# Two gated merges: branch products of chunk pairs two to seven as seven quarter products

**Profiler page.** The page is one execution under the profiler, slowest core; times in us unless marked ns, Lnnn a source line. Parts: engine busy times, 40 slices in busy tenths (PEclk is TensorE's granted clock), DMA queues, the critical chain, the costliest instruction groups (busy, mean ns, idle before and its releaser), DMA issues. The chain is left out here.

```text
span 2805.3 us, 44443 instructions
## 1 busy us (share of the span) xinstructions
PE 2702.1 (96%) x18774; PEld 2284.3 (81%) x18774; DVE 1439.1 (51%) x2809; ACT 516.5 (18%) x1101; POOL 0.2 (0%) x4
## 2 busy tenths in 40 slices
PE   8999999999999999999999999999998999998887
PEld 8998799999988999898988998888897555544443
DVE  7778777687554875544435657466433211111112
ACT  1001410010043100213010012344301211111111
POOL 0000000000000000000000000000000000000000
PEclk9999999999999999999999999999999999999999
DMA  7644145455353543445644443555466899999997
GB/s 234 216 148 168 56 156 177 140 181 180 121 136 134 167 162 136 119 116 141 170 150 150 150 136 93 158 155 152 112 153 242 374 426 428 427 428 426 427 429 329
DMA packets 371440, 589.15 MB, mean 210 GB/s; under 512 B 17328, under 2 KB 328912, under 8 KB 349136
## 3 DMA queue, kind: packets, MB, share of 16 engines
q1 hardware_dynamic: 366480, 582.21, 59.0%
q10 hardware_dynamic: 4800, 4.63, 0.6%
HBM read 585.72 MB, written 1.08 MB: 209 GB/s over the span
## 5 line engine op out<-in xcount | busy, mean ns | idle before, releaser
L843 PE MATMUL bank<-xh,ring 128*128 128x128 f32 x2112 | 267.4, 277 | 3.9 <-DVE xh L426 3.9
L843 PEld LDWEIGHTS bank<-xh,ring 128*128 128x128 f32 x2112 | 252.7, 194 | 4.9 <-DMA ring<-in_ffn_w_in 2.7
L3709 DVE TENSOR_TENSOR wk<-bank,wk 128x256 f32<-128x256 f32 x43 | 26.1, 608 | 434.4 <-PE bank L3534 434.4
L1163 PE MATMUL bank<-big,ring 128*128 128x128 f32 x1320 | 159.7, 275 | 0.0
L1163 PEld LDWEIGHTS bank<-big,ring 128*128 128x128 f32 x1320 | 153.5, 192 | 0.1
L732 PE MATMUL bank<-xh,ring 128*128 128x256 f32 x704 | 152.3, 379 | 0.0
L732 PEld LDWEIGHTS bank<-xh,ring 128*128 128x128 f32 x704 | 133.8, 190 | 18.2
L2274 PE MATMUL bank<-big,ring 128*128 128x256 f32 x640 | 141.2, 379 | 1.5 <-ACT big L2864 1.0
L2274 PEld LDWEIGHTS bank<-big,ring 128*128 128x128 f32 x640 | 120.4, 190 | 17.6 <-ACT big L2864 1.2
L3555 PE MATMUL bank<-ring,wk 128*64 128x512 f32 x464 | 105.9, 598 | 15.0 <-ACT wk L3620 15.0
L2753 PE MATMUL bank<-hT,ring 128*128 128x256 f32 x512 | 115.5, 382 | 0.0
(11 more groups left out here) (505 smaller groups left out, 4707.8 us busy)
## 6 DMA issues: line engine op xcount, KB each, us to landing
ring<-in_ffn_w_in SPq DMA_DIRECT2D x88, 1024.0 KB
ring<-in_w_expert_down SPq DMA_DIRECT2D x29, 2048.0 KB
ring<-in_w_in SPq DMA_DIRECT2D x96, 512.0 KB
ring<-in_ffn_w_out SPq DMA_DIRECT2D x40, 1024.0 KB
ext<-in_w_expert_gate SPq DMA_DIRECT2D x15, 2048.0 KB, 34.7
big<-in_w_expert_up SPq DMA_DIRECT2D x15, 2048.0 KB, 36.2
ring<-in_w_expert_gate SPq DMA_DIRECT2D x14, 2048.0 KB
ring<-in_w_expert_up SPq DMA_DIRECT2D x14, 2048.0 KB
```

The lines of the kernel that those rows point to most:

```text
L843: last = nc.tensor.matmul(k.bank[:, 2 * (n % 4) + p // 4, (p % 4) * P:(p % 4 + 1) * P], a[:, c, m * P:(m + 1) * P], b[:, c, :], start=c == ...
L1163: last = k.nc.tensor.matmul(k.bank[:, self.BANK[p], m * P:(m + 1) * P], a[:, i, m * P:(m + 1) * P], b[:, i, :], start=j + i + m == 0, stop ...
L3709: chain(v.tensor_tensor(by_row, up, gate, ALU.mult), self.hid_ready)
```

**Starting point.**

| what | value |
|---|---|
| median of 3 runs | 2806.73 us (2805.33 to 2809.2) |
| the profiled execution | 2807.46 us, span 2805.3 us |
| TensorE matmul busy | 2702.1 us (96%) |
| VectorE busy | 1439.1 us (51%) |
| ScalarE busy | 516.5 us (18%) |
| granted TensorE clock, mean | 0.993 of full speed |
| DMA, mean over the span | 210 GB/s |
| DMA, last quarter of the span | about 427 GB/s |

**Computes.**

```python
# second block: y_a and y_b are 256 x 1024, the gates come from a 1024-deep product
gates = jax.nn.sigmoid(proj[..., OFF_GATE:] + b_gate[l])
y_a = y_a.transpose(0, 2, 1, 3).reshape(B, S, MLA_HEADS * MLA_V) @ w_o_mla[l]
y_b = y_b.transpose(0, 2, 1, 3).reshape(B, S, MOBA_HEADS * MOBA_HD) @ w_o_moba[l]
x = x + (g_a * y_a + g_b * y_b) @ w_out[l]

# third block: att is 256 x 1024, ssd is 256 x 2048
merged = (jax.nn.sigmoid(gate_a) * (att @ w_branch_attn[l])
          + jax.nn.sigmoid(gate_s) * (ssd @ w_branch_ssd[l]))
x = x + merged @ w_out[l]
```

**Change tried.** Chunks 2 to 7 are taken in pairs. For each pair, branch a's product (two output chunks by two halves of the depth, times two halves of the depth by two halves of the tokens) is made as seven products of quarters, and so is branch b's. The gate products stay as they were. TensorE's order in a pair is gates of the even chunk, gates of the odd chunk, branch a of both, branch b of both. VectorE makes four sums of weights for each branch and pair, four sums of activations for each branch once for each merge, and four sums of products for each branch and pair. Chunks 0 and 1 keep their branch products over 256 tokens. In the third block's merge the weights of branch b for both chunks of a pair become one ring unit, so a pair has three units where it had four. TensorE waits for sums of products instead of merged chunks.

```diff
-        self.TOTAL = {"gate_ready": 2 * KC, "hid_done": KC, "turns": 1, **dict.fromkeys(("combined", "p1_taken", "scaled"), KC - self.c0)}
-        self.order = [(c, u) for c in range(KC) for u in range(self.per)]
+        self.sevens = [("g", c) for c in range(self.c0, 2)]
+        for p in range(1, KC // 2):
+            self.sevens += [("g", 2 * p), ("g", 2 * p + 1), ("a", p), ("b", p)]
+        self.by_pe = [x for x in self.sevens if x[0] == "g" and x[1] >= 2 or x[0] == "a" and self.per == 1]
+        self.TOTAL = {"gate_ready": 2 * KC, "hid_done": KC, "turns": 2, "up_ready": len(self.by_pe),
+                      **dict.fromkeys(("combined", "p1_taken", "scaled"), len(self.sevens))}
+        self.order = [(c, 0) for c in range(KC)]
         if self.per == 2:
-            self.order[0:4] = [(0, 0), (1, 0), (0, 1), (1, 1)]
+            self.order = [(0, 0), (1, 0), (0, 1), (1, 1)]
+            for c in range(2, KC, 2):
+                self.order += [(c, 0), (c + 1, 0), (c, 1)]
...
+    def place(self):
+
+        k = self.k
+
+        def pieces(ap, at, n, size):
+            return [ap[:, at + m * size:at + (m + 1) * size] for m in range(n)]
+
+        hr = k.hR.rearrange("p c n -> p (c n)")
+        if self.per == 1:
+            self.sums_at = {"a": pieces(k.ext, 0, 3, 512), "b": pieces(k.ext, 1536, 3, 512)}
+            self.turn_at = {"a": pieces(k.more, 0, 3, 512), "b": pieces(k.more, 1536, 3, 512)}
+            self.out_at = {"a": k.more[:, 3072:3072 + 7 * P], "b": k.ext[:, 3072:3072 + 7 * P]}
+        else:
+            a = CONST["mask_lt"][0]
+            self.sums_at = {"a": [hr[:, 1536:2048], k.wk[:, 8448:8960], k.ext[:, 3072:3584]], "b": pieces(k.more, 0, 3, 1024)}
+            self.turn_at = {"a": pieces(hr, 0, 3, 512), "b": [k.more[:, 3072:4096], *pieces(k.con, a, 2, 1024)]}
+            self.out_at = {"a": k.late[:, 0:7 * P], "b": k.late[:, 7 * P:14 * P]}
...
-        return [[ga, gb, a, b]] if self.per == 1 else [[ga, gb, a], [b]]
+        return [[ga, gb, a, b]] if self.per == 1 else [[ga, gb, a], [b] if c < 2 else [b, (1, self.yb, self.wb, (c + 1) * P)]]
...
-        return self.k.slot(self.slot_of(j), n * KC * P, chunks, P)
+        return self.k.slot(self.slot_of(j), n * chunks * P, chunks, P)
...
     def banks_left(self, pe):
-        pe.wait_ge(self.merged, self.at(self.merged, KC - 1))
+        pe.wait_ge(self.summed, self.nth(self.summed, "a", KC // 2 - 1))
...
-    def quarter(self, c, half, second):
-        return self.view(self.first(c), second, KC)[:, 4 * half:4 * half + 4, :]
+    def quarter(self, kind, n, half, second):
+
+        m = self.chunks(kind)
+        if kind == "g":
+            v = self.view(self.first(n), second, KC)
+        elif kind == "a" or self.per == 1:
+            v = self.view(self.first(2 * n + second), 2 if kind == "a" else 3, KC)
+        else:
+            v = self.view(self.order.index((2 * n, 1)), second, 2 * KC)
+        return v[:, m * half:m * (half + 1), :]
...
+    def s(self, kind, n, m):
+        if m == 2:
+            return self.quarter(kind, n, 0, 1)
+        if kind == "g":
+            a = self.S_AT + (n % 2) * 1536 + min(m, 2) * 512
+            flat = self.k.wk[:, a:a + 512]
+        else:
+            flat = self.sums_at[kind][min(m, 2)]
...
+    def product(self, kind, n, p, k=1):
+        bank = {"g": 4 + 2 * (n % 2), "a": 0, "b": 2}[kind]
+        return self.k.bank[:, bank + p // 4, (p % 4) * P:(p % 4 + k) * P].rearrange("p (b n) -> p b n", b=k)
+
+    def seven(self, pe, kind, n):

-        for p, w, h in ((self.P1, a(c, 0, 0), b(0, 0)), (self.P2, a(c, 1, 0), b(1, 0)), (self.P3, s(c, 3), b(1, 1)),
-                        (self.P6, s(c, 1), t(1)), (self.P5, s(c, 0), t(0)), (self.P7, s(c, 2), t(2)), (self.P4, a(c, 1, 1), t(3))):
+        m = self.chunks(kind)
+        for p, w, h in ((self.P1, a(kind, n, 0, 0), b(kind, 0, 0)), (self.P2, a(kind, n, 1, 0), b(kind, 1, 0)),
+                        (self.P3, s(kind, n, 3), b(kind, 1, 1)), (self.P6, s(kind, n, 1), t(kind, 1)), (self.P5, s(kind, n, 0), t(kind, 0)),
+                        (self.P7, s(kind, n, 2), t(kind, 2)), (self.P4, a(kind, n, 1, 1), t(kind, 3))):
             if p == self.P3:
-                pe.wait_ge(self.combined, self.at(self.combined, c - self.c0 + 1))
-                pe.wait_ge(self.turns, self.at(self.turns, 1))
-            for q in range(4):
-                last = k.nc.tensor.matmul(self.product(c, p)[:, 0, :], w[:, q, :], h[:, q, :], start=q == 0, stop=q == 3)
+                pe.wait_ge(self.combined, self.nth(self.combined, kind, n))
+                pe.wait_ge(self.turns, self.at(self.turns, 1 if kind == "g" else 2))
+            for q in range(m):
+                last = k.nc.tensor.matmul(self.product(kind, n, p)[:, 0, :], w[:, q, :], h[:, q, :], start=q == 0, stop=q == m - 1)
+            if p == self.P3 and kind == ("b" if self.per == 1 else "a"):
+                last.then_inc(k.w_used, 1)
         return last

...
+    def pair(self, pe, p):
+
+        k = self.k
+        for c in (2 * p, 2 * p + 1):
+            pe.wait_ge(self.loaded(self.first(c)), self.loads(self.first(c)))
+            if c - 2 >= self.c0:
+                taken = ("a", 1) if self.guess and c == 5 else ("g", c - 2)
+                pe.wait_ge(self.summed, self.nth(self.summed, *taken))
+            if self.guess and c == 3:
+                self.guess.pe(pe)
+            self.seven(pe, "g", c).then_inc(self.multiplied, 1)
+        for kind, c in (("a", 0), ("b", 1)):
+            if p == 1:
+                pe.wait_ge(self.merged, self.at(self.merged, c + 1))
+            else:
+                pe.wait_ge(self.summed, self.nth(self.summed, kind, p - 1))
+            if kind == "b" and self.per == 2:
+                j = self.order.index((2 * p, 1))
+                pe.wait_ge(self.loaded(j), self.loads(j))
+            self.seven(pe, kind, p).then_inc(self.multiplied if kind == "a" and self.per == 1 else k.w_used, 1)
...
-        for j in range(1 if self.heads else 2, self.UNITS):
-            c, u = self.order[j]
-            if c >= 2 and u == 0:
-                pe.wait_ge(self.merged, self.at(self.merged, c - 1))
-            if self.guess and (c, u) == (3, 0):
-                self.guess.pe(pe)
+        for j in range(1 if self.heads else 2, 2 * self.per):
             self.unit(pe, j)
+        for p in range(1, KC // 2):
+            self.pair(pe, p)
...
         for c in range(KC):
-            act.wait_ge(self.k.w_used, self.used(self.first(c)))
             if c >= self.c0:
-                nc.scalar.activation(self.blocks(c, 5, 1), self.product(c, self.P1), ACT.Copy).then_inc(self.p1_taken, 1)
-                act.wait_ge(self.summed, self.at(self.summed, c - self.c0 + 1))
-            elif self.per == 2:
-                act.wait_ge(self.k.w_used, self.used(self.order.index((c, 1))))
+                take_p1("g", c)
+                act.wait_ge(self.summed, self.nth(self.summed, "g", c))
+            else:
...
+            if c >= 2 and c % 2:
+                take_p1("a", c // 2)
+                take_p1("b", c // 2)
...
+    def combine(self, dve, chain, kind, n):
+
+        v, a, s = self.k.nc.vector, self.quarter, self.s
+        units = [self.first(n)] if kind == "g" else [self.first(2 * n), self.first(2 * n + 1)]
+        if kind == "b" and self.per == 2:
+            units = [self.order.index((2 * n, 1))]
+        for j in units:
+            dve.wait_ge(self.loaded(j), self.loads(j))
+        chain(v.tensor_tensor(s(kind, n, 0), a(kind, n, 0, 1), a(kind, n, 1, 1), ALU.add))
+        chain.mark(v.tensor_tensor(s(kind, n, 2), a(kind, n, 0, 0), a(kind, n, 0, 1), ALU.subtract))
+        chain(v.tensor_tensor(s(kind, n, 1), s(kind, n, 0), a(kind, n, 0, 0), ALU.subtract))
+        chain(v.tensor_tensor(s(kind, n, 3), a(kind, n, 1, 0), s(kind, n, 1), ALU.subtract), self.combined)
+    def turned(self, chain, kind, done):
+
+        v, b, t = self.k.nc.vector, self.b, self.turn
+        chain.mark(v.tensor_tensor(t(kind, 0), b(kind, 0, 1), b(kind, 0, 0), ALU.subtract))
+        chain(v.tensor_tensor(t(kind, 2), b(kind, 1, 1), b(kind, 0, 1), ALU.subtract))
+        chain(v.tensor_tensor(t(kind, 1), b(kind, 1, 1), t(kind, 0), ALU.subtract))
+        chain(v.tensor_tensor(t(kind, 3), b(kind, 1, 0), t(kind, 1), ALU.subtract), done)
+    def sums(self, dve, chain, kind, n):
+
+        v = self.k.nc.vector
...
+        dve.wait_ge(self.p1_taken, self.nth(self.p1_taken, kind, n))
+        chain(v.tensor_tensor(blocks(0, 5)[:, 0:5:4, :], twice(blocks(5, 1)), product(self.P2, 2), ALU.add))
+        chain(v.tensor_tensor(blocks(5, 2), twice(blocks(4, 1)), product(self.P5, 2), ALU.add))
+        chain.mark(v.tensor_tensor(blocks(1, 2), blocks(5, 2), product(self.P3, 2), ALU.add))
+        chain(v.tensor_tensor(blocks(3, 1), blocks(6, 1), product(self.P5), ALU.add), self.summed)
+    def dve(self, dve, chain):
+        k, v = self.k, self.k.nc.vector
```

(182 more changed lines are left out.)

**Predicted.** The prediction took TensorE to bound both merges: from 2806.73 us, 15 products at 0.66 us each take off 9.9 us, with 0.5 us allowed for waits, giving 2797.3 us, range 2795 to 2801.5.

**After the run.** New time over old: 0.9972, so close to no change.

| | before | after |
|---|---|---|
| median | 2807.57 us (20 runs) | 2798.61 us (20 runs) |
| ratio after / before | | 0.9972, 95% interval 0.9966 to 0.9978 |
| span of the profiled execution | 2805.3 us | 2797.0 us |
| TensorE matmul busy | 2702.1 us | 2692.2 us |
| VectorE busy | 1439.1 us | 1509.1 us |

The kernel became faster by 0.28%. The medians differ by 8.96 us and the means by 7.99 us (2806.60 and 2798.61); the interval of the ratio corresponds to 6.2 to 9.5 us. The forecast was 2797.3 us.

A forecast was written before the change was run, and what follows sets the result against it.

The forecast's parts named there:

- 0.66 us for each: Both merges, TensorE: seven quarter products take 6.25 us instead of 6.91; 15 such products take 9.9 us off the path.
- about 20 us of VectorE's work against 25 us of TensorE's: Second block's merge, per pair: VectorE's sums and gating fit beside TensorE's work; the third's about 23 against 31 us.
- The tightest place: First pair, after chunk 1: VectorE has about 14.5 us to do, TensorE 14.3 us of work before needing it.
- allowed 0.5 us for all waits: Both merges: 0.5 us allowed in all, stated after the first pair's 14.5 us of VectorE against TensorE's 14.3 us.
- strongest way to the other side: Six pair edges: late weights hold back VectorE's sums for TensorE, 3 us each, giving 2815 us; slower had chance 0.05.
- The last pair of the second block's merge: Merge ends: last pair merged about 5 us after its last product, under the projection's 13.8 us on earlier chunks.
- the experts' transfers start from routing: Expert stage: transfers run at their limit but start from routing, which comes earlier by the same amount.

**Why the prediction was right, and what it left out.**

The forecast was 2797.3 us with a range of 2795 to 2801.5, and the kernel took 2798.61 us. The forecast started from 2806.73 us, the median of three runs, and took 9.4 us off; the median of 20 runs of the kernel before was 2807.57 us. So 0.84 of the 1.3 us between forecast and measurement lie in that start. The gain itself was 8.96 us by the medians and 7.99 us by the means, with 6.2 to 9.5 us as the interval; the forecast 9.4 lies just inside it.

**The main cause.** The kernel became faster because TensorE makes the branch products of chunks 2 to 7 in fewer columns, in two stages where TensorE alone sets the length. A product of depth 1024 for two chunks took 6.91 us over 256 tokens and takes 6.25 us as seven quarter products. There are 15 such products, and the two merges became 3.64 and 5.89 us shorter, 9.53 us in all. With the new order kept and the branch products made over 256 tokens again, the merges lasted 99.13 and 115.38 us, as before the change, and the whole kernel took 0.9996 of its old time. With the last of the seven products made twice in each of the 15 the merges lasted 5.35 and 8.04 us longer and the kernel took 2812.45 us, slower than before the change. So the gain is TensorE's, and neither the order in pairs nor the fewer ring units have a part in it.

**The size of a product's gain.** The prediction took 0.66 us for each from the two durations of the chain of waits, 9.9 us in all. The third block's merge gives 5.89 / 9 = 0.654. Seven eighths of the columns would be 12.5% less; the trace gives 9.5%. The reason is in the pace: a recorded matmul of 256 columns takes 6.91 / 32 = 0.2159 us, and one of 128 columns 87.59 / 784 = 0.1117 us, more than half of it. Eight quarter products would take 8 x 0.893 = 7.15 us, 0.24 more than the wide form, so leaving one out (0.893) wins only 0.65. An estimate from columns alone, 6.91 / 8 = 0.86 us for each, would have forecast 13 us. What the narrow matmuls spend above half the wide ones' time was measured and not explained: the weight loads were busy for all of the time in the windows of the changed merge shown below and for 92.52 of 99.13 us in the second block's merge before, and no run separates their part.

The Trainium skill, page "TensorE: Matmul & The Clock Gate", section "Wait — 56ns, not 53.3ns?", states start to start of warm matmuls as columns / 2.4 GHz plus about 2.5 ns for each, and the page "FP8 and Floating Point Precision", section "TensorE Precision Notes", states four passes for true float32. Two passes to a recorded matmul and 2.5 ns to a pass give an estimate of 111.7 ns at 128 columns, where this trace has 111.7, and of 218.3 ns at 256, where it has 215.9. So the narrow form agrees; at 256 columns the measured cost above the columns, 2.6 ns a record, is half of that estimate.

**VectorE.** The prediction set about 20 us of VectorE's work against 25 us of TensorE's for a pair of the second block's merge. VectorE's timeline of the kernel after has 21.05 us from the first pair's to the second pair's first sum of products (1357.87 to 1378.92), 1.21 of them idle, so 19.8 us of work. It began late and caught up by about 4 us for each pair. Half way through that merge windows of 20 us show VectorE 90% busy and TensorE full:

```profile
1360.00:1380.00 20.00, 20.00 (x181) 20.00 (x180) 17.90 (x37) 2.13 (x7) 0.00 (x0) 1.00 0.85 211
1380.00:1400.00 20.00, 20.00 (x182) 20.00 (x181) 17.94 (x37) 2.69 (x8) 0.00 (x0) 1.00 0.56 210
```

The columns are the window, its length, busy us of TensorE's matmuls, its weight loads, VectorE, ScalarE and GpSimd with their counts, the granted clock, the DMA share and GB/s. A busy share of 90% looks like a second bound and is none: with the first sum of weights of every branch form made twice, 10.4 us more on VectorE, the second block's merge came out only 0.72 us longer, all of it in the one wait there was (TensorE's third product of the first pair began 0.91 us late and not 0.18), and the third's not at all.

**The tightest place.** The prediction put it at the first pair of the second block's merge, 14.5 us of VectorE's work against 14.3 us of TensorE's, and allowed 0.5 us for all waits. It was that place: 0.18 us of wait, and 0.1 more until TensorE was at its pace again. The 14.5 us were right in total, but the items that the prediction names for them (sums of products 1.6, gating 1.1, eight sums of activations 5.5, branch a's sums of weights 2.8) give only 11 us. The timeline shows what is missing: the sums of weights for the next chunk's gates, 2.8 us (1342.79 to 1345.53), and 0.58 us before VectorE could begin. It worked from 1341.22 to 1355.06, 13.84 us. In the third block's merge the same sums ended at 2034.2 us, and TensorE needed them only at 2037.6.

**The weights.** The prediction's strongest way to the other side was that late weights at each pair edge hold back the sums, for 2815 us. That did not happen: in both merges of the kernel after VectorE waited for ScalarE and TensorE and for no transfer.

**What comes behind.** The last pair of the second block's merge was merged at 1420.6 us, 4.6 after the projection had begun (1415.96), and the projection did not wait: it had four older chunks to take first. The stretch from the third block's projection to the end stayed at 680 us (680.05 before, 679.90 after), although the DMA engines were busy for 0.94 of it at about 398 GB/s. With the third block's merge alone changed that stretch was 679.76 us. The prediction's reason, that the experts' transfers start from routing, holds only in part: SyncE issued the first expert's weights ahead of routing, the first of them even before the projection (2120.63 us before, 2106.89 after). The first transfer for an expert that routing chose was issued 51.9 us behind the projection's start before and 51.8 after, so all of these moved with the merge.

**What the prediction left out.** It summed the path as if the unchanged stages would take the same time in each execution. They did not: between the merges, where the program is the same, the profiled execution after took 2.29 us more. Windows of 10 us show where: there the granted clock is a mixture of 2.4 and 1.2 GHz (from 1727 to 1730 us of the kernel after each single microsecond stands at 0.50, from 1718 to 1726 at 1.00). First the kernel before, then the kernel after, then the kernel with the new order and the branch products made over 256 tokens again, which has no such window:

```profile
1420.51:2009.86 589.35, 584.13 (x3304) 524.64 (x3302) 342.90 (x761) 148.00 (x289) 0.00 (x0) 0.99 0.48 140
1790.00:1800.00 10.00, 10.00 (x62) 9.19 (x61) 4.80 (x14) 5.17 (x7) 0.00 (x0) 0.87 0.46 139
1800.00:1810.00 10.00, 10.00 (x41) 8.46 (x40) 3.85 (x14) 3.82 (x4) 0.00 (x0) 0.79 0.67 187
```

```profile
1415.96:2007.60 591.64, 585.80 (x3304) 525.92 (x3303) 344.08 (x765) 146.91 (x287) 0.00 (x0) 0.99 0.48 141
1720.00:1730.00 10.00, 7.75 (x47) 6.42 (x46) 7.61 (x18) 3.24 (x12) 0.00 (x0) 0.84 0.62 157
1790.00:1800.00 10.00, 10.00 (x57) 8.97 (x56) 6.40 (x16) 3.44 (x7) 0.00 (x0) 0.83 0.75 213
1990.00:2000.00 10.00, 8.87 (x44) 7.77 (x44) 4.68 (x10) 3.23 (x8) 0.00 (x0) 0.83 0.63 157
```

```profile
1418.02:2004.01 585.99, 580.77 (x3303) 522.09 (x3302) 341.44 (x757) 146.75 (x286) 0.00 (x0) 1.00 0.49 143
```

The missing share of the clock times 10 us, summed over all windows of the stretch, is 3.4, 5.1 and 0 us (one more window after, at 0.99, counts 0.1). 585.99 plus that is 589.4 and 591.1, against 589.35 and 591.64 measured. So the stretch's spread is the clock's, up to 0.6 us. Idle time of TensorE in such a window does not decide it alone: from 1720 to 1730 us it was busy 7.75 of 10 us after, at 0.84, and 8.02 of 10 us before, at full clock. Of the 2.29 us between the merges 1.7 (5.1 less 3.4) are the clock's. Less these 2.29 us, and with 0.91 and 0.15 us won in the other unchanged stretches, the 9.53 us of the merges become the 8.30 us between the profiled spans. The clock's part shows over many executions too. A straight line through the times of 80 executions of six kernels against their mean granted clock, with a level for each kernel, has a slope of 2.5 us for each 0.001 of the clock and leaves 9.5 us between before and after at the same clock. That is an estimate, good to about 1 us: the same line puts the kernel with its branch products made wide again 0.9 us below before. The mean granted clock was 0.9932 in 26 executions before and 0.9929 in 20 after, with a standard deviation of 0.0008 and 0.0009. Whether the change itself makes the clock fall more often, or this difference is chance, these runs don't settle.

**What to carry to other kernels.**

Where TensorE fills a stage without a gap, seven products for eight pay, but price them by the pace of the narrower matmuls in a trace (here 9.5% less, not 12.5%), since halving the columns does not halve the time of a matmul. The engine that makes the sums may be 90% busy as long as what it has to do for one pair takes less time than TensorE's products of that pair; the place to check is the first pair, where the sums of activations come on top. And an effect of 0.3% is best read from the lengths of the changed stages in two traces: they repeated within 0.01 us here, while the unchanged stretch between them moved by up to 7 us.

**What the runs showed of the hardware.**

- The lengths of the merges repeat to 0.01 us over executions with the same work of TensorE in them: 99.13 us in three of them, 109.50, 109.51 and 109.50 us in three. The unchanged stretch between the merges took 585.99 to 593.14 us in six profiled executions, and the granted clock of its windows of 10 us accounts for it to 0.6 us.
- TensorE's pace on 128 columns was 0.1117 us a recorded matmul both beside a VectorE that did nothing (6.25 us for 56, from 1361.62 to 1367.87, in the kernel before) and beside one that was busy for 6.01 of 6.25 us (56 from 1365.94 to 1372.19, in the kernel after). The Trainium skill, page "SBUF — State Buffer", section "SBUF: two separate sides", states that on the engines' side only the port pair shared by GpSimd and VectorE causes contention, and that TensorE never waits on anyone; the trace agrees.
